# Eight modulation rows moved from block 1's first down phase to its output projection

**Profiler page.** One profiled execution on the slowest core, in us unless ns is written; L12 is line 12 of the kernel. 1 busy time (PEld: TensorE's weight loads), 2 busy tenths in 40 slices (PEclk: granted clock), 3 DMA queues, 4 the chain that ended last, 5 costly groups with the idle time before them and its releaser, 6 DMA issues.

```text
span 2516.9 us, 39335 instructions
## 1 busy us (share of the span) xinstructions
PE 2442.9 (97%) x14736; PEld 2165.5 (86%) x14736; DVE 1515.5 (60%) x2434; ACT 893.3 (35%) x1103; POOL 380.7 (15%) x353
## 2 busy tenths in 40 slices
PE   6999989999999998999999999999999999999999
PEld 5998879999888888867778888888888889999999
DVE  7676767967877765355477776642222364555444
ACT  4443554444222223332232222232222242254443
POOL 2110531211111102332211111001110001000110
PEclk7999989999999999999999999999999999999999
DMA  7877745854655554211135545422222342234545
GB/s 279 277 260 268 260 140 199 272 196 167 209 192 200 175 167 153 80 63 51 67 119 198 197 170 191 161 101 89 94 84 97 104 143 84 68 118 151 184 168 166
DMA packets 79878, 400.19 MB, mean 159 GB/s; under 512 B 8816, under 2 KB 12912, under 8 KB 54704
## 3 DMA queue, kind: packets, MB, share of 16 engines
q1 hardware_dynamic: 77216, 393.39, 45.3%
q0 software_dynamic: 1056, 3.67, 0.4%
q10 hardware_dynamic: 1520, 1.95, 0.2%
HBM read 396.88 MB, written 2.10 MB: 159 GB/s over the span
## 4 chain that ended last, share of the span: by engine, by line
PE 85%; DVE 7%; ACT 3%; DMA 3%; issue 2%; POOL 0%; ACTq 0%; SPq 0%; DVEq 0%; POOLq 0%
PE pg L1159 24%; PE pg L1161 24%; PE pg L1160 24%; DMA raw<-w_d 2%; PE pg L1335 2%; PE pg L1336 2%; PE pg L1337 2%; DVE wlo L2049 1%; PE px L1977 1%; DMA raw<-w_t 1%; ACT whi L662 1%; DVE ada L2089 1%; PE px L1738 1%; PE pg L1777 1%; PE px L1963 1%
## 5 line engine op out<-in xcount | busy, mean ns | idle before, releaser
L1159 PE MATMUL pg<-Yh,whi 128*128 128x256 f32 (+1 forms) x2856 | 958.6, 336 | 27.5 <-DVE Yl L2209 7.6
L1160 PE MATMUL pg<-Yl,whi 128*128 128x256 f32 (+1 forms) x2856 | 948.5, 332 | 0.0
L1161 PE MATMUL pg<-Yh,wlo 128*128 128x256 f32 (+1 forms) x2856 | 948.3, 332 | 0.0
L2054 DVE TENSOR_TENSOR wlo<-raw,whi 128x2048 fp32r<-128x2048 f32 (+1 forms) x202 | 415.0, 2055 | 517.7 <-ACT whi L667 517.0
L1159 PEld LDWEIGHTS pg<-Yh,whi 128*128 128x128 f32 x2856 | 548.0, 192 | 90.4 <-issue 20.9
L1161 PEld LDWEIGHTS pg<-Yh,wlo 128*128 128x128 f32 x2856 | 548.1, 192 | 50.1
L1160 PEld LDWEIGHTS pg<-Yl,whi 128*128 128x128 f32 x2856 | 548.4, 192 | 49.0
L667 ACT ACTIVATE whi<-raw 128x2048 fp32r<-128x2048 f32 (+1 forms) x202 | 348.4, 1725 | 563.8 <-PE pg L1161 521.8
L1159 PE MATMUL pg<-Hh,whi 128*128 128x256 f32 (+1 forms) x1122 | 368.9, 329 | 4.7 <-DVE wlo L2054 3.2
L1160 PE MATMUL pg<-Hl,whi 128*128 128x256 f32 (+1 forms) x1122 | 366.4, 327 | 0.0
L1161 PE MATMUL pg<-Hh,wlo 128*128 128x256 f32 (+1 forms) x1122 | 366.4, 327 | 0.0
(11 more groups left out here) (352 smaller groups left out, 2354.8 us busy)
## 6 DMA issues: line engine op xcount, KB each, us to landing
raw<-w_t SPq DMA_DIRECT2D x194, 1024.0 KB, 5.0
ada<-w_ada SPq DMA_DIRECT2D x200, 512.0 KB, 3.6
raw<-w_d SPq DMA_DIRECT2D x96, 704.0 KB, 4.1
ADA<-w_ada SPq DMA_DIRECT2D x16, 512.0 KB, 14.6
NB<-na_bias POOLq DMA_DIRECT2D x8, 256.0 KB, 2.9
X<-x_t ACTq DMA_DIRECT2D x2, 512.0 KB, 16.7
spectrum<-HF POOLq DMA_DIRECT2D x1, 1024.0 KB, 9.2
X<-ctx_t SPq DMA_DIRECT2D x1, 1024.0 KB, 7.4
```

The costliest lines, as they stand in the source:

```text
L1159: pe.matmul(out, w_hi, y_hi, start=first, stop=False)
L1160: pe.matmul(out, w_hi, y_lo, start=False, stop=False)
L1161: return pe.matmul(out, w_lo, y_hi, start=False, stop=last)
L2054: dve.tensor_tensor(wlo[:, n % 2, 0:size], raw[:, n % 2, 0:size], whi[:, n % 2, 0:size].bitcast(F32), ALU.subtract)\
```

**Old kernel.**

| what | value |
|---|---|
| median of three runs | 2516.24 us (2515.27 to 2519.93) |
| the profiled execution's own time; its span | 2518.71 us; 2516.9 us |
| TensorE matmul busy | 2442.9 us (97%) |
| VectorE / ScalarE / GpSimd busy | 1515.5 / 893.3 / 380.7 us |
| one row's multiply and sum (L2089) | 1218 ns |
| a row, 512 KB: issue to landing, median | 3.6 us |
| a weight block, 1,024 KB / 704 KB: issue to landing, median | 5.0 / 4.1 us |
| context, 1,024 KB: issue to landing | 7.4 us |
| the four first slices of 62.9 us moved | 279, 277, 260 and 268 GB/s |

**Task.**

```python
mod = silu(c) @ w_ada + b_ada          # 9 x 1024 numbers: 72 rows of 128
(sh1, sc1, gt1, sh2, sc2, gt2, sh3, sc3, gt3) = split(mod, 9)
h = h + 0.5 * gt1 * swiglu(modulate(rmsnorm(h), sh1, sc1), w_ffn1_gu, w_ffn1_down)
merged = mixer(modulate(rmsnorm(h), sh2, sc2) @ w_in)   # attention and gating
h = h + gt2 * (merged @ w_out)
h = h + 0.5 * gt3 * swiglu(modulate(rmsnorm(h), sh3, sc3), w_ffn2_gu, w_ffn2_down)
```

**Patch.** Rows 46 to 53 are no longer loaded and summed in `b1_down1`, which keeps eight (one per two blocks). The input projection's 18 rows become rows 46 to 63, and rows 64 to 71 go to `b1_out`, two per block, in the general loop of `load`: there the load of a block's weights is followed by the two rows of the block before it, and VectorE takes the two sums of a block ahead of its subtraction and its residual adds.

```diff
-ADA_RATE = {"b1_gu1": 1, "b1_down1": 1, "b1_gu2": 1, "l0_gu1": 2, "l0_down1": 1,
+ADA_RATE = {"b1_gu1": 1, "b1_out": 2, "b1_gu2": 1, "l0_gu1": 2, "l0_down1": 1,
             "l0_gu2": 2, "l0_down2": 1}
-ADA_MORE = {"b1_in": 18, "l0_down1": 2}
+ADA_MORE = {"b1_down1": 8, "b1_in": 18, "l0_down1": 2}
...
+                if name == "b1_down1":
+                    weights(0, 0)
+                    with sp.Fori(0, 3) as j:
+                        for v in range(2):
+                            weights(j * 2, 2 * v + 1)
+                            weights(j * 2, 2 * v + 2)
+                            unit(j * 2, ADA_BASE[name] + v)
+                    weights(6, 1)
+                    weights(6, 2)
+                    unit(6, ADA_BASE[name])
+                    weights(6, 3)
+                    unit(6, ADA_BASE[name] + 1)
+                    return
...
                 def slot_units(j, last, u):
-                    if last and name in ADA_MORE:
+                    if name == "b1_down1":
+                        if u % 2:
+                            unit(j * 2, ADA_BASE[name] + u // 2, 1)
+                    elif last and name in ADA_MORE:
                         last_units(name, j * per, u)
```

**Predicted.** The prediction took TensorE to bound the stretch, so only its stops count. From 2516 us it took 7 us of down-phase gains and added 19 us for the output projection: 2528 us, range 2520 to 2536, slower 0.85.

**Effect.** New time over old: 1.0041, so close to no change.

The changed kernel takes 2527.12 us (median of 8 runs, 2525.17 to 2529.42) against 2516.62 us for the kernel before; the ratio is 1.0041, 95% interval 1.0031 to 1.0051. The profiled execution after took 2526.63 us, its span is 2524.8 us.

The account below looks back on a forecast made before the run.

Parts of the forecast that it names:

- Half of the first down phase's rows gone lets the weight loads keep pace: First down phase: TensorE's waits for weight blocks' low halves, 3.2 us of ScalarE's load waits reaching it, shrink; gain about 4 us.
- At the phase's end the next phase's first load is no longer held behind a row's issue: End of first down phase: the input projection's first block goes out early, ending VectorE's 4.10 us idle wait; gain some 3 us.
- In the output projection the two row buffers make each issue wait for the sum two rows before: Output projection: context and next phase's first weights stand behind the eighth row, issued when the sixth is summed, about 393.
- The block lands at about 404 on the clock of the kernel before, and the last add moves by 19 us: Output projection's end: copy and subtraction end near 408, the last residual addition moves from 393.27 to about 413, 19 us later.
- The way to the other side: Output projection: queued loads hide behind the last two blocks' products, leaving 7 us gain, 3 us cost: 2512 us; faster 0.09.
- The rival that the moved bytes themselves cost the time: Output projection, posed with the experiments: 4 MB of rows take transfer time, 15 us at some 270 GB/s; no chance given.
- The rival that VectorE's sums cost it: Output projection, posed with the experiments: VectorE's time for eight more sums of 1.2 us causes the loss; no chance given.

**Why the prediction was right.**

The main cause: eight rows put into the output projection made SyncE's one queue hold back the next phase's first weight block until the sum of the sixth row was done, and VectorE, which takes its work in program order, stood still 12.63 us for that block with the residual adds of the last two blocks behind it. With that one load alone moved ahead of the last two rows and the context, and every row still loaded and summed, the kernel took 2511.9 us, not 2527.1, and the stretch from the first residual add of the projection to the last fell from 31.03 to 20.08 us (13.06 us before the change).

- *Half of the first down phase's rows gone lets the weight loads keep pace, about 4 us.* Right in mechanism, too small: from the phase's first product to its last it took 69.93 us before and 63.23 us after, 6.7 us less. The forecast went by the 3.2 us in which TensorE is shown as idle for VectorE's low half, and that is too little, since a product is shown as busy for 0.28 us where the next one starts after 0.12. A weight block took 5.7 us from issue to landing before and 4.1 us after, and ScalarE no longer waited for a load of that phase. Two things changed together there, fewer row bytes and an order with two weight blocks ahead of each row; no run separates them.
- *At the phase's end the next phase's first load is no longer held behind a row's issue, some 3 us.* Right. From TensorE's last product to the last residual add it took 5.09 us before and 2.29 us after, 2.8 us less. Both gains together are 9.5 us where the forecast had 7. On the clock the last add came 7.29 us earlier, at 243.11, near the 7 by luck: the phase began 2.21 us later in that execution. With the eight other rows left out altogether the kernel took 2510.1 us against 2516.9, so most of this gain reaches the end.
- *In the output projection the two row buffers make each issue wait for the sum two rows before, and the context and the next weights stand behind the eighth row.* Right. The four last row issues held the queue for 10.70 us, the context left at 384.13 and the weights at 384.84. The Trainium skill says in "DMA: Bandwidth & Descriptors", section "Anatomy of one DMA — SWDGE (gpsimd) path", that any wait on a semaphore happens on the issuing sequencer before dispatch, and not in the DMA engines. The section is about loads that GpSimd issues, and the queue here is SyncE's; the trace agrees there too, in that everything behind the waiting row in the same queue left late.
- *The block lands at about 404 on the clock of the kernel before, and the last add moves by 19 us.* Right in mechanism and near in size. ScalarE took the block at 394.42; with the 9.11 us by which the projection ran early that is 403.5. The transfer came out right by two misses that offset each other: the forecast had 2.5 MB at 270 GB/s, and in the 10.7 us from the eighth row's issue to the block 3.67 MB moved, at 345 GB/s, since the load behind the block was under way too. The loss from first to last add was 17.97 us (the forecast's own 413 less 393.27 is 19.7, and its sum used 19). The term that was too large is the way from the end of the subtraction to the last add: 3.56 us (398.57 to 402.13) where the forecast had about 5. Of that, 0.4 us is the price of two row sums: 1.39 us each from one sum's start to the next (365.31 to 366.70), not 1.6.
- *The way to the other side, that the queued loads hide behind the last two blocks' products.* It did not come: TensorE ran out of products, with 15 of them between 388 and 396 us, while the load was still under way.
- The rival that the moved bytes themselves cost the time is worth a smaller part: with the eight rows loaded as 32 of 1024 columns the stretch was 4.15 us shorter and VectorE still waited 10.63 us. The rival that VectorE's sums cost it is a part too: with the sums over 32 of 1024 elements the stretch was 5.71 us shorter, and the wait still 12.85 us. These parts overlap with that of the order and are not to be added.
- *The sum, 2516 - 7 + 19 = 2528.* Measured 2527.12, closer than its terms: they came out as -9.5 and +18.0, 8.5 us together, where the medians differ by 10.5. The other 2 us are not placed; the time from the last add of the projection to the end of the span alone goes from 2120.0 to 2125.6 us over the six traces (2123.6 before, 2122.7 after).

What stays open: with the one load moved ahead the stretch was still 7.0 us longer than before. Of these, 2.0 us lie between the third and the fourth block's residual adds and are the last two sums: with short sums that part is gone (1.48 us, against 3.56 with the change and 1.54 before). Another 3.75 us lie between the first and the second block's adds, where ScalarE waits for the fourth block's weights, which land late behind two rows; there short loads and short sums each take away about 2 us (2.15 and 1.79), so bytes, sums and order are not told apart. That kernel's whole time fell by more than the stretch explains (15 against 11 us); 2.5 us are an earlier start of the projection in that execution, the rest is within the interval.

**What to carry to other kernels.**

Before small loads are moved into a phase with idle bandwidth, write down what stands behind them in the same issue queue, and in the consumer's program order: a load that must wait for a buffer holds back every later load of that queue, however urgent. Put the next phase's first weights ahead of the loads that wait, and ask which additions stand behind the work that needs those weights. A wait that looks like a slow transfer can be a late issue, as here, where 9 us of the 11 that the moved load gave back were wait in the queue; the queue's own timeline tells the two apart. To price a phase's stops, take its first and its last product and not the engine's busy time.

**What was not expected of the hardware.**

The forecast counted with 270 GB/s, the average of the early phases. The loads that queued up behind the late issue moved faster in part. From 384 to 390 us, with the last row, the context and the weights under way, they moved 287 GB/s (1.72 MB in 1028 packets); from 390 to 395 us they moved 421 GB/s (2.11 MB in 512 packets). In slices of 0.3 us the rate was then 437 GB/s again and again (384 to 396 us, GB/s in 40 slices):

```profile
GB/s 246 300 396 341 260 205 246 328 300 253 232 201 242 263 304 345 365 375 239 304 369 379 468 454 464 437 437 437 410 382 437 437 437 437 437 437 382 328 164 55
```

So the 270 of the early phases is no ceiling. Whether their waits or their smaller packets kept them below was not separated. The Trainium skill gives 435 GB/s as the fabric's ceiling ("DMA: Bandwidth & Descriptors", section "Specifications"). The plateau of 437 agrees with it, though single slices lie above (468).
